# Two of the four layer-1 tiles through all experts on TensorE, from one stream of every expert row

## The chip, the cores and the metric

The kernel runs on one core of a Trainium2 chip, in one launch. The metric is device time in microseconds (us): the median of three runs. TensorE is called PE, VectorE DVE, ScalarE ACT, GpSimd POOL and SyncE SP, as in the profile. All tensors are f32 (a few index tensors are uint32).

## The reference

The model is a two-layer backbone on 512 latent and 256 context tokens with D = 1024. Each layer norms and modulates, projects, runs three kinds of token mixing, projects back and adds; then it norms and modulates again (h2) and adds a PEER expert network. Only the expert network of the last layer matters here, and there the context tokens are no longer computed:

```
def peer_ffn(h, wq, subkeys, u, v):        # per block of 128 tokens
    q = (hx @ wq).reshape(tb, 8, 2, 64)
    s1 = einsum('thd,nd->thn', q[:, :, 0], subkeys[0]);  s2 = ... subkeys[1]     # 128 scores each
    v1, i1 = top_k(s1, 16);  v2, i2 = top_k(s2, 16)
    cand = v1[..., :, None] + v2[..., None, :];  cid = i1 * 128 + i2
    top, pos = top_k(cand, 16);  eid = take_along_axis(cid, pos)                # 8 x 16 experts per token
    gate = softmax(top)
    act = gelu(einsum('td,thkd->thk', hx, u[eid]))
    return einsum('thk,thkd->td', gate * act, v[eid])
```

So each token picks 128 of 16,384 experts. An expert is one row of 1024 numbers in `u` and one in `v` (4 KB each). After the last layer a final RMSNorm gives the output.

## The kernel before, in words

A tile is 128 tokens, one per partition. `experts()` handles the second half of a layer: six tiles in layer 0, four in layer 1. It opens with the output projection, the second norm (`Y` then holds h2) and the queries. Then each tile has two phases.

- **U phase.** POOL issues 128 indirect gathers (`pool.indirect_dma_start`, L1757), one per expert slot: each fetches for all 128 tokens the `u` row of that slot, 512 KB. DVE forms one dot product per gather (L2317, a fused multiply and sum over 1024 columns). Its two operands are the gathered rows, in SBUF, and a copy of the tile's h2 that ACT has put into a PSUM bank (`hold_h`, L1837).
- **V phase.** gelu and gate give the weights; PE turns weights and expert numbers so that experts of one token stand on the partitions (L2100, L2133). POOL issues 128 gathers of `v` rows (L1764), and PE sums them with weights: `weighted_sum` (L2147) takes four gathers at a time, 8 matmuls of a 32-column stationary and 512 columns, so 32 groups a tile. Beside it DVE retrieves the next tile's experts (`retrieve`: eight head searches L1432 to L1469, then splitting, choosing and softmax, L1476 to L1549), so the next U phase can start at once. `add_out` (L2265, L2269) adds the scaled sum to `X`.

The gathers land in a ring of sixteen places of 4 KB per partition, tiles `U` (8) and `V` (8); until the queries are done, `V` holds `wq`, and only the eight places of `U` are in use. POOL waits for a place to be free: for the dot of the gather sixteen back, or for the weighted-sum group that read it. In the last layer each finished tile gets its final norm and its store (L1795) while the next tile is running; only the last tile's stand after everything.

The order on each engine is the program order of its block; semaphores tie the engines together. There is no scheduler.

## Time and profile before

| | |
|---|---|
| device time, median of 3 runs | 4572.17 us (4569.06 to 4572.31) |
| profiled execution, span | 4564.8 us |
| layer-1 expert phases of the four tiles, first dot to end | 3203.0 to 4564.8, 1361.8 us |
| of it: tile 0 U phase / V phase | 187.8 / 163.2 us |
| of it: tile 1 U phase | 168.5 us |
| of it: last tile's V phase / what follows its last sum | 165.6 / 12.2 us |
| busy over the span: PE / DVE / ACT / POOL | 2219.0 / 2602.0 / 447.4 / 2589.7 us |
| all DMA | 1497.28 MB, mean 328 GB/s |

The profile is one execution. Its span of 4564.8 us is the time from its first to its last instruction; the page gives no device time of that execution, so the median of the runs stands 7.4 us above the span. In the rows below a window is given by its start and end in us from the span's start, and "x" counts instructions. In the 40-slice view of the page the expert phases are the slices in which DMA stands at 9 and the rate at about 409 GB/s.

### The profile page before, as it was taken

How to read it: one execution, taken by the hardware profiler on the slowest of the kernel's cores; microseconds unless marked ns; L12 is line 12 of the kernel's file. 1: busy time of each engine (PE TensorE's matmuls, PEld its weight loads, DVE VectorE, ACT ScalarE, POOL GpSimd, SP SyncE). 2: the span in 40 equal slices, each digit the busy share in tenths (PEclk: the TensorE clock that was granted, in tenths of full speed). 3: DMA queues.
4: the chain of work that ended last, by engine and by line, in shares of the span. 5: the costliest groups of instructions: out<-in, count | busy, mean ns of one | idle time of the engine just before them, and what ended most of it. 6: DMA issues, size and time to landing. Idle time of an engine off the chain costs nothing. (4 is left out here: it accounts for less than half of the span.)

```text
span 4564.8 us, 35548 instructions
## 1 busy us (share of the span) xinstructions
PE 2219.0 (49%) x11745; PEld 1075.9 (24%) x11745; DVE 2602.0 (57%) x5865; ACT 447.4 (10%) x936; POOL 2589.7 (57%) x2779
## 2 busy tenths in 40 slices
PE   7996889343053052051165787698415025025034
PEld 2434665110010010010023644365401001001001
DVE  2116568963954945946845700456983873872940
ACT  1004541000000000000000000352100000000000
POOL 1103302777767767777767563220677767767765
PEclk9997899777576576576567898789758558558568
DMA  6840033999999999999999998102899999999998
GB/s 223 278 160 30 22 109 137 396 409 409 410 409 409 409 400 409 410 401 409 409 393 407 400 403 342 69 21 100 324 409 409 410 409 408 410 404 403 410 408 333
DMA packets 453076, 1497.28 MB, mean 328 GB/s; under 512 B 60786, under 2 KB 94150, under 8 KB 446110
## 3 DMA queue, kind: packets, MB, share of 16 engines
q0 software_dynamic: 368640, 1342.34, 74.2%
q1 hardware_dynamic: 46808, 82.78, 5.3%
q10 hardware_dynamic: 37446, 69.88, 4.6%
q8 instruction: 96, 1.57, 0.1%
q14 instruction: 86, 0.70, 0.0%
HBM read 1477.10 MB, written 17.73 MB: 327 GB/s over the span
## 5 line engine op out<-in xcount | busy, mean ns | idle before, releaser
L1757 POOL DMA_INDIRECT experts_U<-in_peer_u_dram,experts_expert x768 | 727.4, 947 | 713.4 <-PE experts_acc L1986 442.2
L2317 DVE CUSTOM_DVE_ANT_0 experts_U<-experts_U,experts_acc 128x1024 f32<-128x1024 f32 x768 | 929.0, 1219 | 62.2 <-DMA experts_U<-in_peer_u_dram,experts_expert 35.1
L2317 DVE CUSTOM_DVE_ANT_0 experts_V<-experts_V,experts_acc 128x1024 f32<-128x1024 f32 x512 | 621.0, 1220 | 580.9 <-DMA experts_V<-in_peer_u_dram,experts_expert 562.2
L1764 POOL DMA_INDIRECT experts_V<-in_peer_v_dram,experts_turned x640 | 605.4, 946 | 273.0 <-issue 176.2
L1764 POOL DMA_INDIRECT experts_U<-in_peer_v_dram,experts_turned x640 | 608.4, 951 | 234.0 <-issue 164.1
L2133 PE MATMUL experts_pair<-small,experts_w 128*128 128x128 f32 x10 | 4.7, 475 | 1383.8 <-DVE experts_w L2276 1383.8
L2147 PE MATMUL experts_acc<-experts_U,experts_lent 128*32 128x512 f32 x2560 | 436.8, 814 | 351.1 <-DMA experts_U<-in_peer_v_dram,experts_turned 351.1
L2147 PE MATMUL experts_acc<-experts_V,experts_lent 128*32 128x512 f32 x2560 | 428.6, 800 | 325.2 <-DMA experts_V<-in_peer_v_dram,experts_turned 325.2
L1757 POOL DMA_INDIRECT experts_V<-in_peer_u_dram,experts_expert x512 | 484.9, 947 | 174.4 <-issue 104.4
L2133 PEld LDWEIGHTS experts_pair<-small,experts_w 128*128 128x128 f32 x10 | 1.8, 183 | 1386.4 <-DVE experts_w L2276 1386.4
L428 PE MATMUL proj_acc<-W,HT 128*128 128x512 f32 (+3 forms) x752 | 295.8, 547 | 17.5 <-DMA W<-in_w_in_dram 15.2
L2147 PEld LDWEIGHTS experts_acc<-experts_U,experts_lent 128*32 128x32 f32 x2560 | 94.9, 131 | 678.0 <-issue 678.0
L2092 PE MATMUL experts_keys<-experts_QT,Y 128*128 128x240 f32 (+1 forms) x1040 | 229.8, 380 | 25.6 <-DMA experts_QT<-in_w_in_dram 24.5
L2147 PEld LDWEIGHTS experts_acc<-experts_V,experts_lent 128*32 128x32 f32 x2560 | 94.5, 129 | 608.7 <-issue 608.7
L2092 PEld LDWEIGHTS experts_keys<-experts_QT,Y 128*128 128x128 f32 x1040 | 201.3, 197 | 69.8 <-issue 28.5
L2265 DVE TENSOR_TENSOR experts_lent<-experts_acc,experts_G 128x1024 f32<-128x1024 f32 x10 | 12.2, 1221 | 349.8 <-PE experts_acc L2147 349.8
L1432 DVE MAX8 experts_val<-experts_keys 128x8 f32<-128x128 f32 x160 | 39.7, 289 | 287.5 <-PE experts_keys L1420 286.2
L524 DVE COPY PR<-proj_acc 128x512 f32<-128x512 f32 (+3 forms) x47 | 28.8, 616 | 285.7 <-PE proj_acc L428 285.7
L428 PEld LDWEIGHTS proj_acc<-W,HT 128*128 128x128 f32 x752 | 140.3, 193 | 176.0 <-issue 126.2
L1918 ACT ACTIVATE experts_gelu<-experts_dots 128x128 f32<-128x128 f32 x10 | 3.1, 309 | 1660.5 <-DVE experts_dots L2317 1660.5
L1986 PE MATMUL experts_acc<-experts_U,experts_YT 128*128 128x512 f32 x320 | 143.8, 607 | 1.0 <-DMA experts_U<-in_w_out_dram 1.0
L476 POOL TENSOR_TENSOR Y<-small,Y 128x896 f32<-128x896 f32 x8 | 16.7, 2081 | 185.5 <-DMA Y<-rpb_pad 185.5
(273 smaller groups left out, 3080.0 us busy)
## 6 DMA issues: line engine op xcount, KB each, us to landing
proj_ada<-in_ada_w_dram ACTq DMA_DIRECT2D x40, 1024.0 KB, 5.5
W<-in_w_in_dram SPq DMA_DIRECT2D x9, 2048.0 KB, 12.8
experts_U<-in_peer_u_dram,experts_expert POOLq DMA_INDIRECT x768, 14.0
experts_QT<-in_w_in_dram ACTq DMA_DIRECT2D x12, 960.0 KB, 18.4
experts_V<-in_peer_v_dram,experts_turned POOLq DMA_INDIRECT x640, 12.9
experts_U<-in_peer_v_dram,experts_turned POOLq DMA_INDIRECT x640, 12.8
PR<-in_ada_w_dram SPq DMA_DIRECT2D x8, 1024.0 KB, 17.4
experts_U<-in_w_out_dram SPq DMA_DIRECT2D x4, 2048.0 KB, 11.8
```

Source lines behind the costliest of these rows:

```text
L428: mm = nc.tensor.matmul(acc[:, i % BANKS, 0:wd], HT[:, k, t * P:(t + 1) * P], w[:, c % WR, k, 0:wd], start=k == 0, stop=k == KD - 1)
L476: nc.gpsimd.tensor_tensor(table, bcast(m.window, 1, 14), table, ALU.subtract).then_inc(windowed, 1)
L524: nc.vector.tensor_copy(PR[:, t, c0:c0 + wd], acc[:, i % BANKS, 0:wd]).then_inc(ev, 1)
L1432: ins = nc.vector.max(val[:, half, 0:8], score[half])
L1757: pool.indirect_dma_start(into, None, u_rows, bass.IndirectOffsetOnAxis(ap=s.expert[:, j % 2, k:k + 1], axis=0)).then_inc(done, 16)
L1764: pool.indirect_dma_start(into, None, v_rows, bass.IndirectOffsetOnAxis(ap=s.turned[:, j % 2, e:e + 1], axis=0)).then_inc(done, 16)
L1986: mm = nc.tensor.matmul(out_acc[:, half], turn_out[:, i % 2, k], w_out[:, k, half * 512:(half + 1) * 512], start=k == 0, stop=k == KD - 1)
L2092: mm = nc.tensor.matmul(ps[:, u % 2, 0:WIDTHS[c]], next_turned_into(i)[:, k], next_w[:, c % 2, k, 0:WIDTHS[c]], start=k == 0, stop=k == KD ...
L2133: nc.tensor.transpose(tr[:, P:2 * P], s.w[:], m.ident).then_inc(wtr, 1)
L2147: mm = nc.tensor.matmul(acc[32 * c:32 * c + 32, 0, half], s.spread[:, e * 32:e * 32 + 32], place_of(v_number(V * GROUP + c))[0][:, 512 * h ...
L2265: nc.vector.tensor_tensor(s.part_out, acc[:, 0].rearrange("p a b -> p (a b)"), s.G[:, stream], ALU.mult).then_inc(scaled, 1)
L2317: nc.vector.tensor_tensor_reduce(out=rows, in0=rows, in1=h_bank(), scale=1.0, scalar=0.0, op0=ALU.mult, op1=ALU.add, accum_out=s.dots[:, j ...
```

## The change

Layer 0 is as before. In layer 1 `experts()` gives way to a new function `mixed()`, with `NG` = 2 gathered tiles and `ND` = 2 dense tiles.

- **Tile 0** is gathered: a U phase with the ring of eight, then a V phase, now also with the eight places of `U` only. The second operand of every dot (L3083) is h2 itself in SBUF (`Y`), for the PSUM banks are used otherwise.
- **Beside tile 0's V phase** DVE retrieves both dense tiles, one after the other. Each tile's picks (two subkey numbers and the gate, for 128 slots) are turned by PE, and then 32 "quads" build the gates as a dense matrix: for four tokens DVE makes eight 128x128 one-hot matrices (`tensor_scalar`, L3120 and L3121), PE multiplies them in four matmuls (L2906), ACT writes the bank to a staging tile with a stride. SP stores each block of 32 tokens to DRAM (eight stores of 2.1 MB, in pieces of 512 B), and waits for all of them.
- **The dense stream.** The 16,384 experts of the layer come as 128 chunks of 128 rows, as plain loads on SP's queue: the chunk's `u` rows (512 KB, two places), its `v` rows (512 KB, eight places), and for every four chunks their gates (0.52 MB). One step of PE is: `score_chunk` (L2924, h2 of 256 tokens against the chunk, 8 matmuls of 256 columns), `turn_chunk` for the chunk two ahead (L2915, 8 transposes), and in two of every four steps two "parts" (`value_part`, L2937: 4 matmuls of 512 columns each, that add the `v` rows of four chunks for one tile and one half of D). ACT does the gelu of the scores and evacuates the transposes; DVE multiplies by the gates (L3131) and adds each part to `X` (L3144).
- **Tile 1** is gathered beside the dense stream, by `PLAN`: during 12 steps its experts are retrieved, during 68 its 128 dots are made, during 46 its 32 weighted-sum groups; two steps and the drain follow.
- **The end.** The `X` of the dense tiles, spilled before, is loaded again and added to the scaled sums; then all four tiles are normed and stored.

In the rows of the order that follow, x8 stands for eight such instructions in a row. On PE, in the V phase of layer 1's first tile, before (`experts_lent` holds the spread weights, `experts_keys` the scores of the next tile):

```order
L2100 MATMUL experts_pair<-small,experts_chosen 128x128
L2133 MATMUL experts_pair<-small,experts_w 128x128
L1420 MATMUL experts_keys<-experts_sub,experts_QT 128x128 x4
L2147 MATMUL experts_acc<-experts_V,experts_lent 32x512 x16
L2147 MATMUL experts_acc<-experts_U,experts_lent 32x512 x16
L1420 MATMUL experts_keys<-experts_sub,experts_QT 128x128 x4
```

And in the same place after, from the last of the first dense tile's key scores on:

```order
L1440 MATMUL experts_banks<-experts_sub,experts_arena 128x128 x4
L2888 MATMUL experts_banks<-experts_U,experts_lent 32x512 x56
L2898 MATMUL experts_banks<-small,experts_sel 128x128 x2
L2898 MATMUL experts_banks<-small,experts_gate 128x128
L2906 MATMUL experts_banks<-experts_arena 128x128 x16
L2888 MATMUL experts_banks<-experts_U,experts_lent 32x512 x8
L2906 MATMUL experts_banks<-experts_arena 128x128 x16
```

All groups now read places of `U`, and from group 13 on four quads (x16) stand ahead of each weighted-sum group; the second tile's quads stand behind the last group, as `L2906` x128.

On PE, in the dense stream beside tile 1's dots, after (nothing stands there before: PE had no work in a U phase but the next transposes):

```order
L2924 MATMUL experts_banks<-Y,experts_arena 128x256 x8
L2915 MATMUL experts_banks<-small,experts_arena 128x128 x8
L2937 MATMUL experts_banks<-experts_V,experts_arena 128x512 x8
L2924 MATMUL experts_banks<-Y,experts_arena 128x256 x8
L2915 MATMUL experts_banks<-small,experts_half 128x128 x8
L2937 MATMUL experts_banks<-experts_V,experts_arena 128x512 x8
L2924 MATMUL experts_banks<-Y,experts_arena 128x256 x8
L2915 MATMUL experts_banks<-small,experts_arena 128x128 x8
```

The first two steps shown have two parts each (x8 is two parts), the third has none, nor has the one after it; the transposes alternate between the two places of `u` chunks (`experts_arena`, `experts_half`).

On DVE, in a U phase, before (the dots of layer 1's first tile with pieces of the search between them):

```order
L1438 MATCH_REPLACE experts_rest<-experts_val,experts_keys 128x128
L2317 ISA experts_U,experts_dots<-experts_U,experts_acc 128x1024
L2317 ISA experts_dots 128x1
L1443 MAX experts_val<-experts_rest 128x8 x2
L2317 ISA experts_U,experts_dots<-experts_U,experts_acc 128x1024
```

And after, in tile 1's U phase:

```order
L3083 ISA experts_U,experts_dots<-experts_U,Y 128x1024
L3083 ISA experts_dots 128x1
L3131 TENSOR_TENSOR experts_arena<-experts_arena 128x256
L3144 TENSOR_TENSOR X<-X,experts_banks 128x512 x2
L3083 ISA experts_U,experts_dots<-experts_U,Y 128x1024
```

The dot's operand `experts_acc` (PSUM) has become `Y` (SBUF), here and in tile 0, and the dense stream's multiply and adds stand between the dots.

The diff, without the parts of `mixed()` that repeat `experts()`:

```diff
--- before.py
+++ after.py
...
+CHUNKS, CGROUP = NKEYS, 4
+CGROUPS = CHUNKS // CGROUP
+BLOCK = 32
+MIXED = {1: (2, 2)}
...
+        "numbers": np.ascontiguousarray(np.broadcast_to(np.arange(NKEYS, dtype=np.float32), (P, NKEYS))),
...
+        m.gates = nc.dram_tensor("dense_gates", (CGROUPS * P, NT * P // BLOCK, CGROUP * BLOCK), F32, kind="Internal").ap()
+        m.spilled = nc.dram_tensor("spilled", (NT * P, D), F32, kind="Internal").ap()
...
-        experts(nc, m, l, t0, Y, out)
+        (mixed if l in MIXED else experts)(nc, m, l, t0, Y, out)
...
+    if not by_rows:
+        return
...
+PLAN = {1: [("R", 1, 12, 1), ("U", 1, 68, None), ("V", 1, 46, None)]}
+PARTS_AT = [2, 2, 2, 0]
...
+        u_places = [arena[:, 0:D], half_out[:].rearrange("p a n -> p (a n)")]
+        while free + D <= NT * D + 2 * D + 512:
+            u_places.append(arena[:, free:free + D])
+            free += D
+        UR = len(u_places)
+        VR = RING
...
+        def place_of(n):
+            return s.U[:, n % RING], ug[n % RING], 16 * (n // RING + 1)
...
+        def parts(c):
+            q, i = c // CGROUP - 1, c % CGROUP
+            if not 0 <= q < CGROUPS:
+                return range(0)
+            at = [min(sum(PARTS_AT[:x]), 2 * ND) for x in range(CGROUP + 1)]
+            return range(2 * ND * q + at[i], 2 * ND * q + at[i + 1])
...
+                for b in range(NB):
+                    sp.wait_ge(quad_ev, 8 * (b + 1))
+                    sp.dma_start(gate_blocks[:, :, b].rearrange("q p x -> p q x"),
+                                 staging[:, b % 2].rearrange("p (q c) t -> p q (c t)", c=CGROUP)).then_inc(staged[b % 2], 16)
+                for x in range(2):
+                    sp.wait_ge(staged[x], 16 * (NB // 2))
+                for c in range(CHUNKS + 1):
+                    if c < CHUNKS:
+                        if c >= UR:
+                            sp.wait_ge(c_turn, 2 * (c - UR + 1))
+                        sp.dma_start(u_places[c % UR], u_chunks[c]).then_inc(u_in[c % UR], 16)
+                    if c:
+                        v, q = c - 1, (c - 1) // CGROUP
+                        if q >= 2 and v % CGROUP == 0:
+                            sp.wait_ge(c_part, 2 * ND * (q - 1))
+                            sp.wait_ge(c_mult, CGROUP * (q - 1))
+                        if v % CGROUP == 0:
+                            sp.dma_start(GT[:, q % 2].rearrange("p n c t -> p n (c t)"), gate_blocks[q, :, 0:NB]).then_inc(w_gate[q % 2], 16)
+                        sp.dma_start(s.V[:, v % VR], v_chunks[v]).then_inc(v_in[v % VR], 16)
...
+                def evacuate_quad(n):
+                    act.wait_ge(quads, n + 1)
+                    b = n // 8
+                    if n % 8 == 0 and b >= 2:
+                        act.wait_ge(staged[b % 2], 16 * (b // 2))
+                    at = n % 8 * 4
+                    nc.scalar.activation(staging[:, b % 2, :, at:at + 4], quad_banks[n % 4].rearrange("p (t i) -> p i t", t=4),
+                                         ACT.Copy).then_inc(quad_ev, 1)
...
+                def quad(n):
+                    pe.wait_ge(hots, n + 1)
+                    if n >= 4:
+                        pe.wait_ge(quad_ev, n - 3)
+                    for t in range(4):
+                        mm = nc.tensor.matmul(quad_banks[n % 4][:, t * P:(t + 1) * P], hot2[:, n % 2, t], hot1[:, n % 2, t],
+                                              start=True, stop=True)
+                    mm.then_inc(quads, 1)
+                def turn_chunk(c):
+                    pe.wait_ge(u_in[c % UR], 16 * (c // UR + 1))
+                    if c:
+                        pe.wait_ge(c_evac, 2 * c)
+                    for k in range(KD):
+                        mm = nc.tensor.transpose(d_turn[:, k // 4, (k % 4) * P:(k % 4 + 1) * P], u_places[c % UR][:, k * P:(k + 1) * P], m.ident)
+                        if k % 4 == 3:
+                            mm.then_inc(c_turn, 1)
+                def score_chunk(c):
+                    pe.wait_ge(c_evac, 2 * (c + 1))
+                    if c:
+                        pe.wait_ge(c_gelu, c)
+                    for k in range(KD):
+                        mm = nc.tensor.matmul(d_scores.rearrange("p (t n) -> p t n", n=P), UT[:, c % 2, k * P:(k + 1) * P],
+                                              dense_h[:, :, k], start=k == 0, stop=k == KD - 1)
+                    mm.then_inc(c_score, 1)
+                def value_part(n):
+                    q, d, half = n // (2 * ND), n % (2 * ND) // 2, n % 2
+                    if n % (2 * ND) == 0:
+                        pe.wait_ge(c_mult, CGROUP * (q + 1))
+                        for v in range(CGROUP * q, CGROUP * q + CGROUP):
+                            pe.wait_ge(v_in[v % VR], 16 * (v // VR + 1))
+                    if n >= 2:
+                        pe.wait_ge(c_add, n - 1)
+                    for x in range(CGROUP):
+                        mm = nc.tensor.matmul(d_acc[:, n % 2], WT[:, (CGROUP * q + x) % WR, d * P:(d + 1) * P],
+                                              s.V[:, (CGROUP * q + x) % VR, 512 * half:512 * half + 512], start=x == 0, stop=x == CGROUP - 1)
+                    mm.then_inc(c_part, 1)
+                def step(c):
+                    if c < CHUNKS:
+                        score_chunk(c)
+                    if c + 2 < CHUNKS:
+                        turn_chunk(c + 2)
+                    for n in parts(c):
+                        value_part(n)
...
+                beside = []
+                for x in range(ND):
+                    at = 21 * x
+                    beside += [(at + 2 * n, scores, (NG + x, n)) for n in range(4)]
+                    beside += [(at + 13, turn_picks, (x,))]
+                    beside += [(at + 13 + n // 4, quad, (32 * x + n,)) for n in range(32)]
+                for g in range(GROUPS):
+                    for at, what, of in beside:
+                        if at == g:
+                            what(*of)
+                    weighted_sum(0, g)
+                for at, what, of in beside:
+                    if at >= GROUPS:
+                        what(*of)
+                turn_chunk(0)
+                turn_chunk(1)
...
+                        if kind == "V" and i:
+                            for g in share(i - 1, n - 1, GROUPS):
+                                weighted_sum(j, g)
...
+                def dot(j, k):
+                    rows, done, count = place_of(u_number(j, k))
+                    dve.wait_ge(done, count)
+                    nc.vector.tensor_tensor_reduce(out=rows, in0=rows, in1=Y[:, tiles[j]],
+                                                   scale=1.0, scalar=0.0, op0=ALU.mult, op1=ALU.add,
+                                                   accum_out=s.dots[:, j % 2, k:k + 1]).then_inc(dots, 1)
...
+                def quad_hots(x, n):
+                    if 32 * x + n >= 2:
+                        dve.wait_ge(quads, 32 * x + n - 1)
+                    for t in range(4):
+                        e = 4 * n + t
+                        nc.vector.tensor_scalar(hot2[:, n % 2, t], numbers[:], picks[:, 1, e:e + 1], None, ALU.is_equal)
+                        ins = nc.vector.tensor_scalar(hot1[:, n % 2, t], numbers[:], picks[:, 0, e:e + 1], picks[:, 2, e:e + 1],
+                                                      ALU.is_equal, ALU.mult)
+                    ins.then_inc(hots, 1)
+                def multiply(c):
+                    q = c // CGROUP
+                    dve.wait_ge(c_gelu, c + 1)
+                    if c % CGROUP == 0:
+                        dve.wait_ge(w_gate[q % 2], 16 * (q // 2 + 1))
+                    w = WT[:, c % WR].rearrange("p (n t) -> p n t", t=BLOCK)
+                    nc.vector.tensor_tensor(w, w, GT[:, q % 2, :, c % CGROUP], ALU.mult).then_inc(c_mult, 1)
+                def add_part(n):
+                    q, t, half = n // (2 * ND), d0 + n % (2 * ND) // 2, n % 2
+                    x = m.X[:, t, 512 * half:512 * half + 512]
+                    dve.wait_ge(c_part, n + 1)
+                    if q == 0:
+                        if n == 0:
+                            dve.wait_ge(spilled, 16)
+                            dve.wait_ge(squared, T)
+                        nc.vector.tensor_copy(x, d_acc[:, n % 2]).then_inc(c_add, 1)
+                    else:
+                        dve.wait_ge(c_add, n - 2 * ND + 1)
+                        nc.vector.tensor_tensor(x, x, d_acc[:, n % 2], ALU.add).then_inc(c_add, 1)
+                def step(c):
...
+                    if 1 <= c <= CHUNKS:
+                        multiply(c - 1)
+                    for n in parts(c - 1):
+                        add_part(n)
...
+                for k in range(SLOTS):
+                    dot(0, k)
+                    if k == 76:
+                        take_turned(0)
+                    else:
+                        next(finding, None)
+                for _ in soften(nc, dve, link, s, sems, 0, 0):
+                    pass
+                weigh(0)
+                dve.wait_ge(number_in, 16)
+                for x in range(ND):
+                    for _ in retrieve(nc, dve, link, s, sems, ps, l, 1 + x, 0, by_rows=False):
+                        pass
+                    take_picks(x)
+                    for n in range(32):
+                        quad_hots(x, n)
+                add_out(0)
...
+                        if kind == "U":
+                            if i == 1:
+                                if j > 1:
+                                    add_out(j - 1)
+                            for k in share(i, n, SLOTS):
+                                dot(j, k)
+                                if k == 48:
+                                    take_turned(j)
+                        if found is not None:
+                            for _ in share(i, n, PIECES):
+                                next(finding, None)
...
+                add_out(NG - 1)
+                while c <= LAST:
+                    step(c)
+                    c += 1
+                dve.wait_ge(unspilled, 16)
+                for x in range(ND):
+                    stream = 1 if dense[x] < CT else 0
+                    row = m.X[:, dense[x]]
+                    dve.wait_ge(c_add, PARTS - 2 * (ND - 1 - x))
+                    nc.vector.tensor_tensor(row, row, s.G[:, stream], ALU.mult).then_inc(rescaled, 1)
+                    dve.wait_ge(rescaled, x + 1)
+                    nc.vector.tensor_tensor(row, row, s.V[:, x], ALU.add).then_inc(xdone, 1)
...
```

## Rows read from the trace of the kernel before

**Rows 1.** Windows of layer 1's expert phases; columns as in the first row.

```profile
core 0: us, PE busy (x) PEld busy (x) DVE busy (x) ACT busy (x) POOL busy (x), PEclk, DMA share, GB/s
3203.00:3390.80 187.80, 48.86 (x291) 43.64 (x289) 181.58 (x383) 15.45 (x24) 131.48 (x137) 0.63 0.97 374
3390.80:3554.00 163.20, 90.58 (x529) 21.87 (x529) 55.12 (x240) 3.00 (x7) 121.95 (x129) 0.79 1.03 409
3554.00:3722.50 168.50, 2.19 (x17) 0.64 (x17) 159.16 (x262) 4.23 (x6) 126.35 (x135) 0.52 1.03 410
4552.60:4564.80 12.20, 0.00 (x0) 0.00 (x0) 4.01 (x5) 2.63 (x4) 0.00 (x0) 0.64 0.11 44
3218.00:3260.00 42.00, 42.00 (x258) 38.57 (x256) 42.00 (x131) 3.93 (x10) 25.93 (x29) 1.00 0.95 347
```

**Rows 2.** Waits, 3200 to 4560: who waits for what, us, times, longest.

```profile
DVE experts_V L2317 <- DMA experts_V<-in_peer_u_dram,experts_expert: 214.5, 4, 72.1
PE experts_acc L2147 <- DMA experts_U<-in_peer_v_dram,experts_turned: 160.0, 64, 4.2
```

**Rows 3.** Timeline of PE: start, duration, what, count of records, idle before.

```profile
3141.84 13.90 PE L1986 MATMUL experts_acc<-experts_U,experts_YT 128*128 128x512 f32 x32
3155.58 1.04 PE L1973 MATMUL experts_acc<-small,Y 128*128 128x128 f32 x8
3232.46 27.79 PE L2022 MATMUL experts_acc<-experts_lent,experts_V 128*128 128x256 f32 x128
3840.57 1.92 PE L2147 MATMUL experts_acc<-experts_U,experts_lent 128*32 128x512 f32 x16 [1.85 <-DMA experts_U<-in_peer_v_dram,experts_turned]
3845.70 3.21 PE L2147 MATMUL experts_acc<-experts_U,experts_lent 128*32 128x512 f32 x16 [3.21 <-DMA experts_U<-in_peer_v_dram,experts_turned]
```

**Rows 4.** Timeline of ACT: two heads' queries, evacuated one after the other.

```profile
3236.11 0.38 ACT L1868 ACTIVATE experts_QT<-experts_acc 128x256 f32<-128x256 f32 x1 [2.86 <-PE experts_acc L2022]
3239.57 0.38 ACT L1868 ACTIVATE experts_QT<-experts_acc 128x256 f32<-128x256 f32 x1 [3.07 <-PE experts_acc L2022]
```

**Rows 5.** Timeline of DVE and POOL in tile 0's U phase.

```profile
3262.03 0.94 POOL L1757 DMA_INDIRECT experts_U<-in_peer_u_dram,experts_expert  x1 [0.31 <-DVE experts_dots L2317]
3262.95 1.23 DVE L1517 TENSOR_TENSOR experts_hot<-experts_partf,small 128x1024 f32<-128x1024 f32 x1
3263.30 1.68 POOL L1757 DMA_INDIRECT experts_U<-in_peer_u_dram,experts_expert  x1 [0.34 <-DVE experts_dots L2317]
3264.08 1.22 DVE L2317 CUSTOM_DVE_ANT_0 experts_U<-experts_U,experts_acc 128x1024 f32<-128x1024 f32 x1
```

**Rows 6.** Timeline of DVE: two heads' searches start; after the eighth; the end of retrieval.

```profile
3392.47 0.50 DVE L1432 MAX8 experts_val<-experts_keys 128x8 f32<-128x128 f32 x2 [1.74 <-PE experts_keys L1420]
3397.23 0.49 DVE L1432 MAX8 experts_val<-experts_keys 128x8 f32<-128x128 f32 x2
3464.44 0.29 DVE L1476 TENSOR_TENSOR experts_soft<-experts_top 128x128 f32<-128x128 f32 x1
3465.18 0.23 DVE L1489 TENSOR_SCALAR experts_partf<-experts_partf 128x128 f32<-128x128 f32 x1
3465.44 0.23 DVE L1492 TENSOR_SCALAR experts_part<-experts_partf 128x128 uint32<-128x128 f32 x1
3484.16 0.29 DVE L1549 TENSOR_TENSOR experts_gate<-experts_soft,experts_sums 128x128 f32<-128x128 f32 x1
```

**Rows 7.** DMA, 3200 to 4570: queue, count, size, median us from issue to landing.

```profile
out_dram<-Y SPq DMA_DIRECT2D x4, 512.0 KB, 6.6
experts_G<-mods SPq DMA_DIRECT2D x1, 512.0 KB, 7.2
```

**Rows 8.** Landing of the `u` gathers (all of L1757); one instruction of DVE and SP's last.

```profile
DMA to landing us min/median/max: 5.1/15.1/25.7
3208.37 0.69 DVE L2186 TENSOR_TENSOR X<-X,experts_half 128x512 f32<-128x512 f32 x1
4559.29 0.33 SPq L1795 DMA_DIRECT2D out_dram<-Y  x1
```

595 lines of the change are left out of this document (592 added, 3 removed).

## The prediction

> **What bounds the kernel now.** I read the windows of layer 1's expert phases first [rows 1]. In tile 0's V phase and in tile 1's U phase the DMA engines move 409 and 410 GB/s at a share of 1.03; a gather of 524,288 B at that rate is 1.28 us, and 128 of them are 164 us, against 163.2 and 168.5 us measured. Only tile 0's U phase, 187.8 us, is held by something else: DVE is busy for 181.58 us of it. The waits say the same: the dots and the weighted sums both wait for gathers to land [rows 2]. So a gathered tile costs 2 x 164 us of DMA, while PE has 2 to 91 us of work per window. The change trades two tiles' gathers for a stream of all rows and puts their arithmetic on PE, so PE's price of an f32 matmul decides, and I read that next.
>
> **PE's price.** The 13.90 us of the output projection stand with x32, but between two blocks of transposes a tile has 2 halves of 8 matmuls, 16 [rows 3]. The trace keeps two records for each f32 matmul. A matmul of 512 columns is 13.90 / 16 = 0.869 us, not 0.434. The check is on another engine: ACT evacuates one head's queries, 8 matmuls of 256 columns, every 3239.57 - 3236.11 = 3.46 us [rows 4], that is 0.432 each; the 27.79 us with x128 are 64 such, 0.434 each [rows 3]. Eight transposes are 1.04 us. A weighted-sum group is 1.92 us at the full clock, 3.21 at a lower one [rows 3]. While PE works without a break the granted clock is 1.00, the 2.4 GHz level (the window from 3218 to 3260) [rows 1]; these prices are at that clock.
>
> **Dense stream.** Scores: 128 chunks x 3.46 = 443 us. Transposes: 128 x 1.04 = 133. Parts: 32 groups of four chunks x 4 parts x 4 matmuls x 0.869 = 445. Tile 1's weighted sums: 32 x 1.92 = 61. Its key scores: 3. Sum 1085 us, PE always busy, so at full clock. A group of four chunks is 4 x 4.50 + 13.9 = 31.9 us on PE. In the same time DMA has 4.19 MB of rows and 0.52 MB of gates, 11.5 us at 409 GB/s, and 7.5 gathers of tile 1 (9.6 us) or later 11 (14.2 us): 21 to 26 us, hidden under PE. DVE has 7.5 x 1.22 + 4 multiplies (about 0.38, ACT's price of that shape) + 4 adds of 0.69 [rows 4, 5, 8] = 13.4 us, hidden too. ACT about 6.
>
> Where PE may wait: of four steps two have no parts. There a `u` place is freed by one transposition and its new chunk is wanted after one score, one transposition and one more score, 3.46 + 1.04 + 3.46 = 8.0 us. A 512 KB load on SP's queue beside gathers lands 6.6 to 7.2 us after its issue [rows 7], with SP's issue of 0.33 [rows 8] 6.9 to 7.5; with a `v` chunk and the gates ahead in the queue it may be late by 0 to 3 us, once in four steps. I take 1 us x 32 = 32, and 8 for the start: 1125 us. Ends: 1085, and 1276 if PE's gaps let the clock fall to a mean of 0.85.
>
> **Tile 0's U phase.** Same dots, same ring of eight (before, the places of `V` were still lent). New is that both operands of the dot are in SBUF. In before, a dot has one in PSUM, and a gather's issue takes POOL 0.94 us; where it starts 0.35 us into an operation that reads two SBUF tiles (L1517, start 3262.95), it takes 1.68 and ends 0.90 us after the next dot's start, as if it had stood still until then [rows 5]. If every dot does so, an issue falls at a random point of a dot of 1.14 us and waits 0.47 on average (half a dot, 0.57, in the 83% of the phase in which a dot runs, 128 x 1.22 of 187.8 us): 0.94 + 0.31 + 0.47 = 1.72 x 128 = 220 us instead of 187.8. Ends: 188 (the waits stay inside DVE's 181.58 busy us) and 2 x 1.14 x 128 = 292 (each issue misses one whole dot). I take 220, the middle, because the row shows the stall but DVE undisturbed.
> The Trainium skill ("SBUF — State Buffer", section "Who interferes with whom") says that a DVE instruction with two SBUF inputs contends with a GpSimd instruction that reads SBUF, and that the second to issue blocks until the first is done. By that rule alone the sum is the 220 or more; the 1.68 us row agrees with it. The same section infers that `tensor_tensor` does not hold up descriptor generation; by that the phase would stay at 188. The row speaks against it.
>
> **Tile 0's V phase with the gates.** With eight places a place's round is: sum 1.92 to 3.21, three issues apart 3.7, landing 5.1 at least [rows 3, 8]: 10.7 to 12.0 us per eight gathers against 10.24 of pure DMA; I take 5.7 per group of four. Groups 0 to 12: 77 us with the start. The first dense retrieval is 8 x 4.76 + 20.0 = 58 us on DVE [rows 6], hidden there. Groups 13 to 20 carry four quads each. A quad's eight one-hots on DVE are 0.15 (0.23 busy less the overlap that dots show) to 0.26 us apart [rows 6], 1.25 to 2.1 us; PE's four matmuls 0.92. In these groups four block stores of 2.1 MB share the DMA: (4 x 2.1 + 8 x 2.1) MB / 409 GB/s = 62 us, so this reaches 139. Then the second tile's retrieval, 58 us, beside groups 21 to 31, whose key scores wait for it: about 200. Then nothing is left to hide behind: picks 3, 32 quads x 1.25 = 40, the last store 8 (5.1 of it transfer), and only then, since SP waits for all stores, the first chunk 6.6 and its transposes and evacuation 3: 263 us, against 163.2. Ends: 225 (stores free, quads at PE's price) and 293 (quads 2.1).
> The same notes ("DMA: Bandwidth & Descriptors", section "Specifications") name 512 B as the smallest transfer for line rate; the gate stores are just that. No row here shows one of 512 B pieces; if they ran slower, this term would move towards 293, not away from it.
>
> **Tail.** Before, one tile's add, norm and store: 12.2 us [rows 1], of which 5.5 after the last store's issue [rows 8]. After, two tiles are rescaled and added (4 operations of about 1.23, two more than before) and three more norms stand behind it (about 2.7 each, DVE and ACT alternating): 12.2 + 2.5 + 8 = 22.
>
> **Sum.** 220 + 263 + 1125 + 22 = 1630 against 4564.8 - 3203.0 = 1361.8 us: +268. The span becomes 4833. The median of the runs is 7.4 above the profiled span of before, so the time is 4840 us. Nothing ahead of 3203 changes but some order. For a gain the dense stream would have to be under 1361.8 - 505 = 857 us, 26.8 per group of four chunks against my 31.9 of pure matmul time.
>
> **Rivals.** (1) The other side, faster: PE's matmuls cost half, because the records are the matmuls after all (x32 in 13.90 us). Then a group is under 20 us on PE, the stream is bound by DMA: 134 MB of rows, 17 of gates, 134 of tile 1's gathers, 285 MB at 409 GB/s = 697, with the start 740. 220 + 263 + 740 + 22 = 1245, -117: 4455 us. It decides when a group of four takes under 26.8 us. For it: the counts. Against it: 16 matmuls in the program between the transposes, and ACT's 3.46 us per 8. Chance 0.03. (2) Everything clean: 188 + 225 + 1085 + 22 = 1520, +158: 4730 us. For it: PE is a steady bound and the loads are ahead on average; against it: the 8.0 us gap between freed and wanted. Chance 0.13. (3) PE with gaps, lower clock: 1276 for the stream, +419: 4990 us. For it: the V phases have 0.79 at 55% busy [rows 1]; against it: in the stream PE has hardly any idle time. Chance 0.08. (4) The port: each issue misses a whole dot in tile 0, 292 for 220, +340: 4912 us. Chance 0.08. (5) The gates are not the cost I make them, or the change does not do what it says (the dense steps stand behind tile 1's gathers instead of beside them): DMA then would leave PE idle for 128 gathers in each half, up to 328 more; nothing in the order speaks for it. Chance 0.02.
>
> **Chances and range.** The forecast has 0.66. Slower by over 0.2% (9 us, about what a measurement of this kernel can tell from no change) holds for all but rival 1: 0.96. Within 0.2% 0.01, faster 0.03. The range goes from the clean case to just past the port's: 4725 to 4940.
>
> **What would show it.** Right: a windows row of the stream with PE at over 0.95 busy, clock 1.00 and DMA at 270 to 330 GB/s; steps without parts 4.5 us, with parts 11.5 us; a group of four about 32; POOL's issues beside dots in tile 0 spread between 0.94 and 1.7 or more; after tile 0's last weighted sum some 60 us in which DMA is nearly idle. Wrong: a stream with DMA at 409 GB/s and PE waiting for gathers or chunks (rival 1); a clock under 0.9 in the stream (rival 3); POOL's mean in tile 0 at 0.94 (the clean case). If the stream takes 1125 but the rest is off by over 50 us, my gates term failed.

## The result and the profile after

The changed kernel takes 4832.3 us (median of 4 runs, 4828.7 to 4837.2) against 4570.6 (4568.0 to 4572.3): ratio 1.0574, 95% interval 1.0559 to 1.0589. It is slower by 262 us. The forecast was 4840, with a range of 4725 to 4940. The total is right within 8 us, but, as the windows show, two terms of the sum were off by about 50 us each, with opposite signs: that the total came so close is luck.

The windows of the changed kernel, cut at its own events: tile 0's U phase to its weights, the sums of groups 0 to 12, the eight groups with quads, groups 21 to 31 with the second picks, the second tile's quads, the wait for the stream, the stream, the tail (columns as in [rows 1]):

```profile
core 0: us, PE busy (x) PEld busy (x) DVE busy (x) ACT busy (x) POOL busy (x), PEclk, DMA share, GB/s
3203.00:3412.40 209.40, 57.63 (x305) 48.85 (x303) 187.59 (x401) 15.65 (x25) 162.21 (x135) 0.63 0.92 338
3412.40:3504.70 92.30, 49.12 (x244) 13.86 (x244) 56.45 (x244) 2.09 (x6) 49.35 (x53) 0.72 0.86 299
3504.70:3571.90 67.20, 52.50 (x384) 35.91 (x384) 57.49 (x248) 19.00 (x32) 27.83 (x30) 0.95 0.96 337
3571.90:3653.40 81.50, 48.42 (x215) 14.44 (x211) 56.23 (x244) 0.31 (x1) 38.30 (x40) 0.56 0.84 293
3653.40:3711.50 58.10, 39.38 (x256) 33.61 (x256) 57.38 (x250) 18.51 (x31) 0.00 (x0) 0.94 0.39 109
3711.50:3731.70 20.20, 6.32 (x26) 5.00 (x25) 1.25 (x2) 4.27 (x6) 0.00 (x0) 0.53 0.83 277
3731.70:4808.30 1076.60, 1069.29 (x4619) 707.24 (x4618) 344.02 (x756) 191.75 (x391) 287.87 (x256) 0.99 0.72 263
4808.30:4827.00 18.70, 0.00 (x0) 0.00 (x0) 11.45 (x17) 3.93 (x10) 0.00 (x0) 0.60 0.28 113
```

Read the stream's row first: PE is busy for 1069 of 1077 us at a clock of 0.99, and DMA moves 263 GB/s where before it moved 409 [rows 1]. The bound has gone from DMA to PE. Then the rows before it: in none of the five pieces between tile 0's weights and the stream does DMA reach 340 GB/s. They are 319.3 us, with 270 GB/s in the mean; before, one gathered tile's V phase took 163.2. In the chain of work that ended last, PE now has 25% of the span (3% before).

Three entries of the chain of work that ended last, in the stream (start, duration, us), each the second pair of parts of its group:

```profile
3966.46 6.87 PE experts_banks L2937 x16
3997.51 6.87 PE experts_banks L2937 x16
4028.56 6.87 PE experts_banks L2937 x16
```

Timeline of PE there (start, duration, us):

```profile
4004.22 3.62 PE L2924 MATMUL experts_banks<-Y,experts_arena 128*128 128x256 f32 x16
4007.67 1.04 PE L2915 MATMUL experts_banks<-small,experts_arena 128*128 128x128 f32 x8
4008.54 3.62 PE L2924 MATMUL experts_banks<-Y,experts_arena 128*128 128x256 f32 x16
```

A group of four chunks is 31.05 us: four scores of 3.45 and transposes of 0.87 (from start to start), two pairs of parts of 6.87. 8 matmuls of 256 columns have x16: two records for each f32 matmul, as read from [rows 3, 4]. The f32 transposes leave one each: eight have x8.

### The profile page after: what moved, and what is told of

It reads as the page before. It is cut to its first block and busy times, and to the rows that moved or that the text cites. A ratio compares the mean times of both kernels' runs of the same rounds, so it can differ in the third digit from the quotient of the medians.

```text
span 4827.0 us, 43915 instructions
## 1 busy us (share of the span) xinstructions
PE 3127.1 (65%) x15331; PEld 1807.5 (37%) x15331; DVE 2540.4 (53%) x6107; ACT 661.4 (14%) x1365; POOL 2185.8 (45%) x2267
## 5 line engine op out<-in xcount | busy, mean ns | idle before, releaser
L2341 DVE CUSTOM_DVE_ANT_0 experts_V<-experts_V,experts_acc 128x1024 f32<-128x1024 f32 x320 | 388.2, 1220 | 360.2 <-DMA experts_V<-in_peer_u_dram,experts_expert 349.1
L2341 DVE CUSTOM_DVE_ANT_0 experts_U<-experts_U,experts_acc 128x1024 f32<-128x1024 f32 x448 | 541.8, 1219 | 43.1 <-DMA experts_U<-in_peer_u_dram,experts_expert 27.4
L2924 PE MATMUL experts_banks<-Y,experts_arena 128*128 128x256 f32 x2048 | 472.7, 384 | 0.6 <-ACT experts_arena L2714 0.6
L2937 PE MATMUL experts_banks<-experts_V,experts_arena 128*128 128x512 f32 x1024 | 450.0, 592 | 0.9 <-DVE experts_arena L3131 0.9
L1788 POOL DMA_INDIRECT experts_V<-in_peer_v_dram,experts_turned x384 | 362.9, 945 | 170.1 <-issue 105.7
L2924 PEld LDWEIGHTS experts_banks<-Y,experts_arena 128*128 128x128 f32 x2048 | 386.3, 192 | 97.1 <-issue 48.7
L2171 PE MATMUL experts_acc<-experts_U,experts_lent 128*32 128x512 f32 x1536 | 260.6, 810 | 189.7 <-DMA experts_U<-in_peer_v_dram,experts_turned 189.6
L2171 PE MATMUL experts_acc<-experts_V,experts_lent 128*32 128x512 f32 x1536 | 252.2, 786 | 189.2 <-DMA experts_V<-in_peer_v_dram,experts_turned 189.0
L1781 POOL DMA_INDIRECT experts_V<-in_peer_u_dram,experts_expert x320 | 303.5, 948 | 113.6 <-issue 57.6
L3083 DVE CUSTOM_DVE_ANT_0 experts_U<-experts_U,Y 128x1024 f32<-128x1024 f32 x256 | 307.2, 1220 | 19.8 <-DMA experts_U<-in_peer_u_dram,experts_expert 18.0
L3144 DVE TENSOR_TENSOR X<-X,experts_banks 128x512 f32<-128x512 f32 x124 | 85.3, 688 | 378.0 <-PE experts_banks L2937 378.0
L2937 PEld LDWEIGHTS experts_banks<-experts_V,experts_arena 128*128 128x128 f32 x1024 | 189.6, 190 | 216.1 <-issue 214.7
L3131 DVE TENSOR_TENSOR experts_arena<-experts_arena 128x256 f32<-128x256 f32 x128 | 54.2, 424 | 335.0 <-ACT experts_arena L2714 335.0
## 6 DMA issues: line engine op xcount, KB each, us to landing
W<-in_w_in_dram SPq DMA_DIRECT2D x9, 2048.0 KB, 14.1
```

The source lines that it names most:

```text
L1781: pool.indirect_dma_start(into, None, u_rows, bass.IndirectOffsetOnAxis(ap=s.expert[:, j % 2, k:k + 1], axis=0)).then_inc(done, 16)
L1788: pool.indirect_dma_start(into, None, v_rows, bass.IndirectOffsetOnAxis(ap=s.turned[:, j % 2, e:e + 1], axis=0)).then_inc(done, 16)
L2171: mm = nc.tensor.matmul(acc[32 * c:32 * c + 32, 0, half], s.spread[:, e * 32:e * 32 + 32], place_of(v_number(V * GROUP + c))[0][:, 512 * h ...
L2341: nc.vector.tensor_tensor_reduce(out=rows, in0=rows, in1=h_bank(), scale=1.0, scalar=0.0, op0=ALU.mult, op1=ALU.add, accum_out=s.dots[:, j ...
L2924: mm = nc.tensor.matmul(d_scores.rearrange("p (t n) -> p t n", n=P), UT[:, c % 2, k * P:(k + 1) * P], dense_h[:, :, k], start=k == 0, stop ...
L2937: mm = nc.tensor.matmul(d_acc[:, n % 2], WT[:, (CGROUP * q + x) % WR, d * P:(d + 1) * P], s.V[:, (CGROUP * q + x) % VR, 512 * half:512 * h ...
```

## The experiments

Each kernel differs by the edit shown. Four kernels were timed only once: `half_parts`, `least_pe` and the two without gates. The other kernels' runs spread over 7 to 16 us, so their totals carry an error of that size, and the argument goes by their windows. "The stream" runs from its first score to the end of its last part.

### What bounds the stream

**Half of each part's matmuls.**

```diff
-                    for x in range(CGROUP):
-                        mm = nc.tensor.matmul(d_acc...
+                    for x in range(2):
+                        mm = nc.tensor.matmul(d_acc...
```

> Of the changed kernel, each part of the dense stream adds only two of its four chunks (2 matmuls of 512 columns instead of 4), so half of the v sum of the dense tiles is left out; all transfers stay. PE theory (the stream is PE's f32 matmul time and nothing else): 32 groups x 4 parts x 2 matmuls x 0.869 us = 222 us less, a group of four chunks takes 31.05 - 6.95 = 24.1 us, the stream 1077 - 222 = 855, the time about 4610 us. Rival, the stream waits for chunks or gathers: PE's time taken away turns into waits, the group stays above 29 us, the time above 4780.

One run: 4619.8 us, 212 less than the changed kernel (222 expected). Its stream:

```profile
3740.40:4599.00 858.60, 848.93 (x4107) 609.74 (x4106) 343.67 (x755) 191.94 (x391) 287.85 (x256) 0.99 0.88 330
```

858.6 us for 855 expected: 218 us came off the stream for the 222 of PE's work taken away, and in its middle, from 3830 to 4160, PE is busy for 330.0 of 330.0 us. The rival (waits in its place) is out.

**A quarter of the parts, half of the scores.**

```diff
-                    for x in range(CGROUP):
+                    for x in range(1):
...
-                    for k in range(KD):
+                    for k in range(4):
                         mm = nc.tensor.matmul(d_scores...
```

> One of four matmuls of each part and four of eight of each score (three quarters of the v sum and half of the scores' sum are left out); all transfers stay. PE alone would need 4 x (1.73 + 1.04) + 3.48 = 14.6 us per group of four, 530 us in all with tile 1's sums; the bytes need 285 MB / 409 GB/s = 697. If the bytes bound what PE leaves, the stream is 700 to 740 us, DMA at 390 to 410 GB/s, and the time 4455 to 4495, which is where the rival on the other side put it. If each u place's round (freed to landed, about 7 us, two places) bounds it, a step costs at least 4.2 us, which is less than the bytes' 5.3, so it would not show.

One run: 4521.9 us, above the 4455 to 4495 expected. The stream took 764 us, 24 to 64 longer than expected; its middle, in which tile 1's dots run:

```profile
3830.00:4175.40 345.40, 261.49 (x1136) 192.11 (x1136) 201.68 (x364) 93.95 (x189) 145.96 (x117) 0.86 1.01 396
```

Here DMA has the share of 1.01 and PE idles a quarter of the time. A group has 72 records of PE, so by 1136 records it takes 21.9 us (an estimate); the run before had 24.1 and no idle PE in the same stretch. So somewhere between the two the bytes take over. Part of the miss lies at the stream's start, where a tile's retrieval holds the gathers back (264 GB/s in its first 92 us), which my 697 us of pure bytes left out; the middle, too, moves 396 GB/s and not 409. This kernel, with PE's work cut but everything in f32, is already 44 us below the one run of the kernel before that was taken with it (4565.9).

**The same products in bf16.** PE's f32 price is then gone for scores and parts (the transposes stay f32), and the sums are whole.

```diff
+        UT = arena[:, free:free + D].bitcast(BF16)...      # u chunk turned, as bf16
+        h16 = arena[:, free + D:free + 2 * D].bitcast(BF16)...
+        WF = arena[:, free:free + 4 * W]...                # gelu, f32;  WT: weights, bf16
+        u_places.append(s.G[:, 1])                         # a third u place
+        V16 = s.V[:, 4:8]...bitcast(BF16)                  # f32 v chunks in s.V[:, 0:4]
...
+                        nc.scalar.activation(V16[:, c % 8], s.V[:, c % VR], ACT.Copy).then_inc(v_cast, 1)
```

> The changed kernel with scores and parts of the dense stream as bf16 matmuls (the f32 sums stay in PSUM; the result has bf16's precision in these products): ACT writes the turned u chunks and a copy of h2 as bf16 and casts every v chunk (one more 128x1024 operation per chunk, about 1.04 us), DVE writes the weights as bf16; u chunks have three places, f32 v chunks four. All transfers stay. If the price of an f32 matmul alone made the change slower, PE's group of four drops from 31 to under 15 us, the stream is bound by its bytes, 285 MB / 409 GB/s = 697 to 740 us for 1077, and the kernel is faster than before: 4475 to 4515 us against 4571. Break-even is a stream of 815 us. Rival: ACT with 2.6 us per chunk, or the rounds of the chunk places, hold it at 850 us or more, and the kernel stays slower than before.

4492.0 us (4489.9 to 4500.4): ratio to the kernel before 0.983, interval 0.982 to 0.985. Faster by 76 us, under 2% but clear of the spread. The middle of the stream, and the whole of it:

```profile
3830.00:4155.60 325.60, 207.12 (x1205) 142.17 (x1203) 193.66 (x355) 144.95 (x242) 143.18 (x115) 0.82 1.03 409
3734.80:4480.00 745.20, 505.10 (x3083) 311.88 (x3082) 337.21 (x756) 308.94 (x519) 283.36 (x256) 0.84 0.97 380
```

In the middle DMA stands at its 409 GB/s (380 over the whole stream), and PE is busy for 505 of 745 us. The rest of the change stays, with some 325 us ahead of the stream (3409.2 to 3734.8). So the price of the f32 products put the change on the slow side: rival 1's picture is right for a kernel whose matmuls are cheap, and wrong for this one. (The third `u` place and the casts on ACT came along, so the 331 us are not split further. That taking away PE's time is enough with two places, the run before shows. The kernel before was not tried with bf16 products, so this is f32 against bf16.)

### What the 319 us ahead of the stream are

**Without gates.** Picks, quads and stores out.

```diff
-                    sp.dma_start(gate_blocks...
+                sp.wait_ge(sums, GROUPS - 6)
...
-                    take_picks(x)
-                    for n in range(32):
-                        quad_hots(x, n)
...
-                            sp.dma_start(GT[...], gate_blocks[q, :, 0:NB])
+                            sp.dma_start(GT[...], u_chunks[q])
```

> Picks, quads and gate stores are left out (the stream multiplies by other rows of the same size instead of gates); the retrievals of both dense tiles and the ring of eight in tile 0's V phase stay. Ring theory (V phase is a latency round: 13.8 us per eight gathers): 32 groups x 6.9 = 221 us from tile 0's weights to the last sum, first chunk already loaded, so the stream starts about 230 us after the weights instead of 319: time about 4740. Rival, the quads hold the V phase: it goes back to 164 us as before the change, time about 4680.

**Without gates, sixteen places.**

```diff
+            p = (8 + n) % 16 if SLOTS <= n < 2 * SLOTS else n % RING
...
+            return (s.U[:, p] if p < RING else s.V[:, p - RING]), ...
```

> As the kernel without picks, quads and stores, and the v gathers of tile 0 use all sixteen places again, as before the change. Ring theory: the V phase goes from 221 to 164 us (DMA-bound at 1.28 us per gather), 57 us less than the run with eight places, time about 4683. Rival (the retrievals of two tiles on DVE, 2 x 58 us, or the low clock of PE hold the phase): less than 15 us of difference.

One run each: 4726.8 and 4684.0 us (4740 and 4683 expected). From tile 0's weights to the first score, eight places, then sixteen:

```profile
3400.10:3631.70 231.60, 120.22 (x602) 34.14 (x602) 110.17 (x470) 5.20 (x12) 115.94 (x122) 0.66 0.83 295
```

```profile
3414.30:3587.90 173.60, 102.96 (x601) 31.67 (x601) 110.20 (x470) 5.17 (x12) 115.16 (x122) 0.81 0.98 391
```

58.0 us of difference for 57 expected, with both retrievals in both runs (DVE 110 us). So the ring's eight places cost 58 us there, the longer sums at the lower clock included (0.66 against 0.81), and the quads, stores and what waits for them are 319.3 - 231.6 = 87.7 (without them the first chunks load beside the last groups, which is part of it). The totals differ by only 43 us: in the run with sixteen places tile 0's weights come 14.2 us later, in a U phase that the edit does not touch; how much that phase varies is told with the port below. How a round of eight places runs shows in the changed kernel, POOL and PE (start, us, idle before):

```profile
3618.51 3.64 PE L2888 MATMUL experts_banks<-experts_U,experts_lent 128*32 128x512 f32 x16 [0.28 <-DMA experts_U<-in_peer_v_dram,experts_turned]
3622.44 0.94 POOL L2560 DMA_INDIRECT experts_U<-in_peer_v_dram,experts_turned  x1 [1.69 <-PE experts_banks L2888]
3626.17 0.94 POOL L2560 DMA_INDIRECT experts_U<-in_peer_v_dram,experts_turned  x1 [0.30 <-issue]
3632.64 3.64 PE L2888 MATMUL experts_banks<-experts_U,experts_lent 128*32 128x512 f32 x16 [3.35 <-DMA experts_U<-in_peer_v_dram,experts_turned]
```

The sum frees four places at 3622.15, four issues follow until 3626.17, the last lands 6.47 us after its issue, and the next sum of these places runs until 3636.28: 14.1 us per eight gathers, 10.2 of which DMA needs. And the sum takes 3.64 us, where it takes 1.92 among the quads: in this window PE is busy for 48.4 of 81.5 us and its clock is 0.56, so mostly at the lower level (1.2 GHz); among the quads it is busy for 52.5 of 67.2 us at 0.95. The longer sum makes the round 1.7 us longer.

**One-hots in bf16.**

```diff
-        hot2, hot1 = (turn_out[:, x].rearrange(...)
+        hot2, hot1 = (turn_out[:, x]...[:, 0:512].bitcast(BF16)...
+        numbers16 = st.sb("numbers16", [P, NKEYS], BF16)
```

> The changed kernel with the one-hot matrices of the gates in bf16 (0 and 1 are exact, the gate value is rounded to bf16), so DVE writes and reads bf16 and PE's four matmuls of a quad take one pass. In the changed kernel a quad takes 1.81 us, eight one-hots of 0.226 on DVE, and PE waits 0.65 us of it. DVE theory: the quad follows DVE; if a bf16 one-hot costs DVE less (0.15 us would be 1.2 per quad), the 32 quads behind the V phase take 38 us for 58 and the eight groups with quads fall from 8.1 towards 6.9 us: 15 to 30 us less, time 4802 to 4817. Rival: DVE's price is fixed per instruction (0.226 stays) and PE's cheaper matmuls change nothing: under 4 us.

4816.8 us (4813.7 to 4820.6), ratio 1.0541 (1.0525 to 1.0557) against 1.0574 (1.0559 to 1.0589): 15 us less, the intervals just apart, and at the low end of the 15 to 30 expected. From tile 0's weights to the first score it is 307.4 us for 319.3. PE in the tail of the quads, f32 and then bf16:

```profile
3692.35 1.16 PE L2906 MATMUL experts_banks<-experts_arena 128*128 128x128 f32 x8 [0.65 <-DVE experts_arena L3121]
3694.16 1.16 PE L2906 MATMUL experts_banks<-experts_arena 128*128 128x128 f32 x8 [0.65 <-DVE experts_arena L3121]
```

```profile
3672.92 0.61 PE L2908 MATMUL experts_banks<-experts_arena 128*128 128x128 bf16 x4 [0.93 <-DVE experts_arena L3123]
3674.46 0.61 PE L2908 MATMUL experts_banks<-experts_arena 128*128 128x128 bf16 x4 [0.94 <-DVE experts_arena L3123]
```

A quad is 1.81 and then 1.54 us. PE's part halves and its wait for DVE grows, so the quad follows DVE: 0.226 us per one-hot in f32, 0.193 in bf16. Half the bytes take only 15% off DVE's price; my 0.15 was too low for both.

**The first chunks ahead of the last store.**

```diff
+                    if b == NB - 1:
+                        for c in range(UR):
+                            sp.dma_start(u_places[c % UR], u_chunks[c]).then_inc(u_in[c % UR], 16)
                     sp.wait_ge(quad_ev, 8 * (b + 1))
...
```

> The changed kernel with the loads of the first two u chunks put ahead of SP's wait for the last gate store. In the changed kernel PE stands idle for 13.0 us between the last quad and the first transposition, until that store (8.7 us) and then the chunk (3.6 us) have landed. If that chain is all, the transposes and the first scores no longer wait: 10 to 13 us less, time about 4820. Rival: the gates of the first group, still loaded behind the store, take over before DVE's first multiply, and the first part waits for them: then the gain is 0 to 6 us.

4828.4 us (4820.5 to 4832.7), ratio 1.0564 (1.0547 to 1.0582): no difference from the changed kernel that these runs resolve. In the changed kernel, SP, ACT and PE at the stream's start:

```profile
3711.64 0.60 ACT L2699 ACTIVATE experts_V<-experts_banks 128x512 f32<-128x512 f32 x1 [1.21 <-PE experts_banks L2906]
3712.26 0.36 SPq L2595 DMA_DIRECT2D dense_gates<-experts_V  x1
3720.99 0.35 SPq L2603 DMA_DIRECT2D experts_arena<-in_peer_u_dram  x1
3724.64 1.97 PE L2915 MATMUL experts_banks<-small,experts_arena 128*128 128x128 f32 x8 [13.04 <-DMA experts_arena<-in_peer_u_dram]
```

With the edit:

```profile
3729.24 3.72 PE L2927 MATMUL experts_banks<-Y,experts_arena 128*128 128x256 f32 x16
3739.95 1.97 PE L2918 MATMUL experts_banks<-small,experts_arena 128*128 128x128 f32 x8 [6.99 <-DMA experts_arena<-in_peer_u_dram]
```

The wait of 13.0 us is gone: the first score starts 310.6 us after tile 0's weights, for 319.3. But 7.0 us are back one chunk later: the third chunk still stands behind the last store and its wait on SP. That is the rival's form of it, though the `u` chunk took over, not the gates. From the weights to the last part 2 us are left of the gain.

### The port that the dots share with POOL

**The kernel before, dots from SBUF.**

```diff
-                        nc.vector.tensor_tensor_reduce(out=rows, in0=rows, in1=h_bank(),
+                        nc.vector.tensor_tensor_reduce(out=rows, in0=rows, in1=s.H[:, tiles[j]] if l == DEPTH - 1 else h_bank(),
```

> The kernel before, with one edit: in layer 1 the dots read their tile's h2 from SBUF (the same Y that the changed kernel uses) instead of from the PSUM bank. Port theory (an issue on POOL that meets a dot with two SBUF operands stands still until the dot ends): POOL's mean issue in the U phases goes from 0.94 to about 1.26 us as in the changed kernel; with 0.31 between issues that is 1.57 per gather against 1.28 of DMA, so each of four U phases grows by up to 0.29 x 128 = 37 us, the first by about 17: 60 to 130 us in all, time 4630 to 4700. Rival, the stall falls into POOL's slack (POOL is ahead of DMA by its ring of sixteen): under 15 us.

4603.0 us (4593.3 to 4609.4) against 4567.9: ratio 1.0070 (1.0053 to 1.0086), 35 us slower. POOL and DVE in tile 1's U phase:

```profile
3600.14 1.97 POOL L1757 DMA_INDIRECT experts_V<-in_peer_u_dram,experts_expert  x1 [0.30 <-issue]
3602.41 0.94 POOL L1757 DMA_INDIRECT experts_U<-in_peer_u_dram,experts_expert  x1 [0.30 <-issue]
```

```profile
3600.08 1.21 DVE L2317 CUSTOM_DVE_ANT_0 experts_V<-experts_V,Y 128x1024 f32<-128x1024 f32 x1
3601.23 1.21 DVE L2317 CUSTOM_DVE_ANT_0 experts_V<-experts_V,Y 128x1024 f32<-128x1024 f32 x1
3602.37 0.15 DVE L2305 RECIPROCAL experts_stat<-experts_stat 128x1 f32<-128x1 f32 x1
```

The issue that starts 0.06 us into a dot ends 0.88 us after the next dot's start: it has stood still for one whole dot, and then runs beside the next. The issue at 3602.41 starts while no dot runs and takes 0.94. The mechanism of [rows 5] is shown. The size is neither theory's (60 to 130, or under 15): tile 0's weights come 18.4 us later, and from one tile's weights to the next it is 348.4, 337.6 and 333.7 us for 332.1, 332.5 and 332.1. The mean issue in those three tiles is 1.05 to 1.17 us, 14 to 30 us of stall per tile (an estimate: 128 times what is above 0.94), and only 1.6 to 16.3 show. That the rest falls into the lead that POOL has where DMA is the bound fits one number, but was not tested: a `u` gather lands 6.6 us after its issue in the median, for 15.6 before.

**The changed kernel, tile 0's dots from PSUM.**

```diff
+                        nc.scalar.activation(h_bank, Y[:, tiles[0]], ACT.Copy).then_inc(held_h, 1)
...
-                    nc.vector.tensor_tensor_reduce(out=rows, in0=rows, in1=Y[:, tiles[j]],
+                    nc.vector.tensor_tensor_reduce(out=rows, in0=rows, in1=Y[:, tiles[j]] if j else h_bank,
```

> The changed kernel with tile 0's dots reading h2 from a PSUM bank again, as before the change; tile 1's stay in SBUF. Port theory: tile 0's U phase returns to what it was, 194 us from first dot to weights becomes 177, so 12 to 20 us less, time about 4816. Rival, the longer phase has another cause (the first dot is 5 us later, pieces of the search stand elsewhere): no more than 4 us less.

4818.1 us (4810.3 to 4819.4), ratio 1.0544 (1.0526 to 1.0561), 14 us less. Gathers of tile 0's U phase in the changed kernel, and in this one (count, busy, mean ns, idle before):

```profile
L2553 POOL DMA_INDIRECT experts_U<-in_peer_u_dram,experts_expert x128 | 156.2, 1220 | 238.6 <-PE experts_banks L2778 199.9 <-issue 38.7
```

```profile
L2555 POOL DMA_INDIRECT experts_U<-in_peer_u_dram,experts_expert x128 | 124.5, 972 | 252.4 <-PE experts_banks L2784 200.2 <-DVE experts_dots L3091 38.1 <-issue 14.0
```

From the first dot to the weights it is 177.9 us for 194.0. Before the change it was 177.4. DVE's dots take nearly the same time (154.4 us for 155.6); what goes is its wait for gathers, 18.0 us in the changed kernel and 1.0 here.

This phase is the one that varies. In the profiles of the eight kernels that are alike up to here, with dots from SBUF, it took 185.0 to 201.3 us from the first dot to the weights; in the four with dots from PSUM, the kernel before among them, 177.4 to 178.7. So the sign of the port's effect is clear, and its size, 14 us in the medians, is 6 to 24 by execution.

### Where the experiments point

**The four edits together**, and then **three dense tiles** (`MIXED = {1: (1, 3)}`, `PLAN = {1: []}`, `h16` in the spread's place).

> Four edits together: bf16 stream, tile 0's dots from PSUM, the first chunks ahead of the last store, bf16 one-hots. If the steps add, the bf16 stream's 4492 us falls by 14 (PSUM dots), 3 to 10 (chunks) and what the one-hots give (0 to 30): 4440 to 4475. Rival: the stream, now bound by its bytes at 380 to 409 GB/s, takes nothing more and the gains ahead of it still count, since they lie in series: the same range. Only if the phases overlap (the gates' tail is hidden by the transfer backlog) would it stay above 4480.

> The combined kernel with three dense tiles and one gathered (tile 1 goes to the stream too). Its gathers go, 134 MB or 328 us of DMA; the stream has 134 MB of rows and 25 of gates, 389 us of bytes. PE per chunk at the price seen in the bf16 stream: 8 score matmuls of 384 columns, about 1.6 to 2.2, transposes 1.04, 1.5 parts of 4 x 0.22, 1.3: 4.0 to 4.6 us, 128 chunks 510 to 590, so PE or the places' round bound the stream, not the bytes. Ahead of it stand a third retrieval (58 us) and 32 more quads (38 to 58). Sum against the combined kernel: stream 745 to about 560, head +100 to +116: 60 to 90 us less, 4360 to 4410. Rival: the chain of one chunk (load 7, transposition, evacuation, score, with three places) takes over and a step costs over 5.8 us: no gain.

The four together: 4459.0 us (4451.8 to 4460.2), ratio to the kernel before 0.9755 (0.9742 to 0.9769). The steps add: 4492 - 14 - 15 - 4 = 4459, though the 4 of the early chunks is within the spread of the runs, so the exact sum is partly luck. Three dense tiles: 4277.9 us (4273.3 to 4280.0), ratio 0.9361 (0.9349 to 0.9374), 290 us faster than the kernel before, which is all f32, and over 80 us below what I had expected. The way to its stream, and the stream:

```profile
3395.00:3798.60 403.60, 179.97 (x1019) 72.93 (x1020) 314.50 (x1476) 62.95 (x108) 114.68 (x121) 0.62 0.67 226
3798.60:4256.20 457.60, 448.05 (x2801) 291.83 (x2799) 204.23 (x321) 312.83 (x513) 0.00 (x0) 0.99 0.94 351
```

PE bounds the stream again (448 of 458 us busy, clock 0.99, DMA share 0.94), with 3.6 us per chunk where I had 4.0 to 4.6: 458 us for 560 expected. The 404 us ahead of it are 107 more than with two dense tiles, as expected. Its three operations there:

```profile
3906.25 1.46 PE L2950 MATMUL experts_banks<-experts_lent,experts_arena 128*128 128x384 bf16 x8
3907.55 1.04 PE L2940 MATMUL experts_banks<-small,experts_half 128*128 128x128 f32 x8
3908.42 1.89 PE L2962 MATMUL experts_banks<-experts_V,experts_arena 128*128 128x512 bf16 x8
```

A score of 8 matmuls of 384 columns takes 1.30 us from start to start, against 3.45 for 256 columns in f32, and two parts 1.73 against 6.87.

## Why the prediction was right in the whole and wrong in two terms

**PE's price of the stream: right.** 0.869 us for 512 columns became 0.859 (6.87 / 8), 3.46 for a score 3.45. The reading of two records per matmul decided the sign, and the halved parts confirmed it (858.6 us for 855). The transposes were over-priced: I took a block's duration, 1.04, where back to back it costs 0.87, 22 us over the stream. My 32 us for late `u` chunks did not occur: outside the start PE idles for 1.3 us in 955. A chunk lands 6.6 to 6.8 us after its issue, inside the 8.0 us between freed and wanted; there was no late chunk to add. Parts and scores together took 7 us less than their prices. Against these 61 us, start and end cost about 20 us where I had 8: the first score takes 6.17 us at the lower clock of the start, and PE waits for DVE's search. The stream took 1076.6 for my 1125, 48 less, and also less than the 1085 that I called its lower end: the lower end was not one, since it held the 1.04. So this term was too large by a wait that did not come (32) and by the transposes (22); the path, PE, was right.

**The gates: wrong, 319 us for 263, beyond my upper end of 293.** Piece by piece: groups 0 to 12 took 92 for 77, because I priced a group at 5.7 us where it takes about 7. Groups 21 to 31 with the second picks took 81.5 for 64: there I let the retrieval, 58 us on DVE, set the pace, and the round of the places did (11 groups of about 7 us). For a round I had set the least landing (5.1) and a sum between 1.92 and 3.21, and in the round shown they were 6.5 and 3.64: a round through few places was as long as the typical landing, not the least. The quads took 1.81 us each, inside my 1.25 to 2.1, but I took the low end: 58 for 40. The groups with quads took 67 for 62, the last wait 20 for 18. (The pieces as I listed them add to 260.6, not 263.) I expected DMA to be nearly idle in the last 60 us; it moved 109 GB/s there, the second tile's stores. These stores in pieces of 512 B did not push the term up: the last one, alone, landed in 8.7 us for 8.

**Tile 0's U phase: right in kind, half in size.** 209.4 for 220, with 5 us of it a later first dot: of the 32 us that I added for the port, the profiled execution has 17. The port stalls each issue by 0.25 us in the mean (1220 for 972 ns), not 0.47. The row's stall is confirmed, and the run with dots from PSUM shows that it is worth 14 us here.
**Tail: right,** 18.7 for 22 (my pieces add to 22.7). The median stands 5.3 us above the profiled span, for 7.4: the profiled execution took 4828.7 us, 1.7 above its span, and the rest is the spread of the runs.

So + 56 for the gates and - 48 for the stream, - 11 and - 3 for the rest, cancel: 1624 us for 1630. That is luck in the number, not in the sign. With only one of the two errors the forecast would have been 50 us off and still in its range.

**The rivals.** (1) faster, DMA-bound: excluded for f32, and true in bf16, where its 740 us for the stream are 745. (2) clean: wrong, for the V phase. (3) low clock in the stream: wrong, it was 0.99. (4) each issue misses a whole dot: wrong as a mean, though single issues do. (5) dense steps behind tile 1's gathers: wrong, PE waits 1.3 us for gathers in the whole stream.

Not tried: keeping sixteen places beside the gates (the staging tile takes them), and f32 precision with fewer passes. What accuracy bf16 costs on other inputs was not measured.

## What to carry to other kernels

Replacing gathers by a dense stream is a question of the products' price: find out from the program how many matmuls a row of the trace stands for before believing a count, multiply out, and compare with the bytes that go; here f32 cost about four times bf16 (6.87 us for 1.73), and the step to bf16, with one more place for `u`, turned 1.057 into 0.983. Price a ring of few places by a whole round at the latencies and the clock of that very phase, and back-to-back work by the distance of starts, not by durations. And look for what stands in series ahead of a stream: the way to the stream took 156 us more than a plain V phase, with DMA at two thirds of its rate in the mean. By the runs without gates 88 of it are gates and 58 the ring of eight places.
